# Recurrence inputs and spatial values projected with 512 moving columns in place of 256

### Which function is being tuned?

```python
for l in range(DEPTH):                       # DEPTH = 2
    h = rmsnorm(x, norm_g[l])
    proj = h @ w_in[l]                       # contraction over 1024
    (a_q, a_k, a_v, a_gate, b_u, b_v, b_gate,
     c_q, c_f, c_i, c_gate, merge) = jnp.split(proj, SPLIT_IDX, axis=-1)
    ...
    out_b = spatial_gating(jax.nn.gelu(b_u), jax.nn.gelu(b_v), ...) * jax.nn.silu(b_gate)
    f = lb + (1.0 - lb) * jax.nn.sigmoid(fr) # fr = c_f
    oc = hgrn2_chunkwise(c_q, 1.0 - f, c_i, jnp.log(f))
    ...
    x = x + jnp.sum(gates * mixed, axis=2) @ w_out[l]
```

### Which lines change?

The units of `ci` and `bv` are now halves of the contraction (512 rows x 512 columns) instead of halves of the columns. A job takes one block of 128 tokens and moves 512 columns through: 24 matmuls of 512 columns, the first 12 with the first unit and the last 12 with the second. All four jobs of a pair need both units, so the second unit's high part has a place of its own (`w_hi_aside`), and the order of the units, the phases in which units are split (`PREP`) and the steps of the recurrence's second visit (heads 2 and 3) are set anew.

```diff
-         + [(k, p) for p in range(2) for k in ("cf", "cq", "ci")]
+         + [("cf", 0), ("cq", 0), ("ci", 0), ("ci", 1), ("cf", 1), ("cq", 1)]
...
+WIDE = [(UNITS.index((k, 0)), UNITS.index((k, 1))) for k in ("ci", "bv")]
+for _a, _b in WIDE:
+    JOBS_TO[_a] = JOBS_TO[_b]
+ASIDE = [b for _, b in WIDE]
+PREP = {FIRST[UNITS[u - 1]]: u for u in range(1, NU + 1) if UNITS[u % NU] not in (("ci", 1), ("cq", 1), ("bv", 1), ("ag", 1))}
+PREP.update({FIRST[("ci", 0)] - 1: UNITS.index(("ci", 1)), FIRST[("cf", 1)] + 1: UNITS.index(("cq", 1)),
+             FIRST[("bv", 0)] - 1: UNITS.index(("bv", 1)), FIRST[("ag", 0)] + 1: UNITS.index(("ag", 1))})
...
-STEPS = (dict(block_diffs4=10, block_exp4=10, block_ops=11, first_exps=12, first_ops=13, first=13, second_exps=14,
-              first_taken=14, second_ops=15, last_exp=16, last_ops=17, second=17, second_taken=18, carry_exp=19,
-              decayed=20, khat=21),
...
+STEPS = (dict(clamp=8, forget=8, keys=9, block_diffs4=10, block_exp4=10, block_ops=11, first_exps=12, first_ops=13, first=13, second_exps=14,
+              first_taken=14, second_ops=15, last_exp=16, last_ops=17, second=17, second_taken=18, last=18,
+              last_taken=19, carry_exp=19, decayed=20, khat=21),
+         dict(clamp=18, forget=20, keys=21, block_diffs4=24, block_exp4=25, block_ops=26, first_exps=27, first_ops=28, first=28, second_exps=29,
+              first_taken=29, second_ops=30, last_exp=31, last_ops=31, second=31, second_taken=32, last=32,
+              last_taken=33, carry_exp=33, decayed=34, khat=34))
...
+        WHX = [at(f"w_hi_aside{o}", [P, KT * UC], r, f32r) for o, r in enumerate((r_brl + 16 * KB, r_sg))]
...
                     if kind in ("ci", "bv"):
-                        for b in range(2):
-                            tok = slice((2 * t + b) * P, (2 * t + b + 1) * P)
-                            for k in range(KT):
-                                last = three(bank[:, b * UC:(b + 1) * UC], ah[:, k, tok], al[:, k, tok],
-                                             wh[:, k, :], wl[:, k, :], k == 0, k == KT - 1)
+                        first = layer * NU + u - i
+                        tok = slice((2 * i + t) * P, (2 * i + t + 1) * P)
+                        for k in range(KT):
+                            v = first + k // 4
+                            if n == FIRST[(kind, 0)] and k == 4:
+                                pe.wait_ge(w_lo, v + 1)
+                                pe.wait_ge(w_lo_vec, v + 1)
+                            c = slice(k % 4 * T, (k % 4 + 1) * T)
+                            last = three(bank[:, :], ah[:, k, tok], al[:, k, tok], hi_of(v)[:, c], WLO[:, slot(v), c],
+                                         k == 0, k == KT - 1)
...
-                    v = layer * NU + JOBS[n][0] + 1 if n < NJ and JOBS[n][1] == 0 else 0
+                    v = layer * NU + PREP.get(n, -NU)
                     early = n <= FIRST[("cf", 0)] or n < NJ and JOBS[n][0] >= UNITS.index(("merge", 0)) - 1
                     if 1 < v < LAST_OUT and early:
                         split_lo(v)
                     due = 1 < v < LAST_OUT and not early
                     for f, *a in phase[n]:
-                        if due and (f in (normalise, bounds, gate_product, diffs)
+                        if due and (f in (normalise, bounds, gate_product)
+                                    or f is diffs and n == STEPS[1]["block_ops"]
                                     or f is operands and n == STEPS[1]["second_ops"]):
                             split_lo(v)
                             due = False
```

More of the change, by code:

```diff
@@ L64 @@
 LEVELS = 5
-STEPS = (dict(block_diffs4=10, block_exp4=10, block_ops=11, first_exps=12, first_ops=13, first=13, second_exps=14,
-              first_taken=14, second_ops=15, last_exp=16, last_ops=17, second=17, second_taken=18, carry_exp=19,
-              decayed=20, khat=21),
-         dict(block_diffs4=24, block_exp4=25, block_ops=26, first_exps=27, first_ops=28, first=28, second_exps=29,
-              first_taken=29, second_ops=30, last_exp=31, last_ops=31, second=32, second_taken=33, carry_exp=34,
-              decayed=35, khat=35))
+STEPS = (dict(clamp=8, forget=8, keys=9, block_diffs4=10, block_exp4=10, block_ops=11, first_exps=12, first_ops=13, first=13, second_exps=14,
[4 more added lines that the diff above has]
+              last_taken=33, carry_exp=33, decayed=34, khat=34))
 MASKS = 4 * (LEVELS + 1)
@@ L174, in build @@
         TP = at("product", [P, 2, T], r_at)
-        ST = at("state", [P, 2, 3, P], region(3))
+        ST = at("state", [P, 2, 3, P], r_st := region(3))
         r_sg = region(4)
@@ L181, in build @@
         TT = at("full", [P, 2, T], r_tt := region(4))
-        KS = at("k_groups_swapped", [P, T], r_tt + 2 * KB)
+        KS = at("k_groups_swapped", [P, T], r_st)
+        WHX = [at(f"w_hi_aside{o}", [P, KT * UC], r, f32r) for o, r in enumerate((r_brl + 16 * KB, r_sg))]
         CST = at("consts", [P, NC_], region(NC_ * 4 / KB))
@@ L344, in jobs_to, with hi_turn, hi_of, hi_user @@
             return v // NU * NJ + JOBS_TO[v % NU]
+        def hi_turn(v):
+            layer, u = divmod(v, NU)
+            return layer * (NU - len(ASIDE)) + u - sum(a < u for a in ASIDE)
+        def hi_of(v):
+            if v % NU in ASIDE:
+                return WHX[ASIDE.index(v % NU)][:, :]
+            return WHI[:, hi_turn(v) % WB, :]
+        def hi_user(v):
+            return max(w for w in range(v) if w % NU not in ASIDE and hi_turn(w) == hi_turn(v) - WB)
         def raw_of(v):
@@ L367, in unit_load @@
                 return (buf, w(MG + n * D + p * UC, UC))
-            c0 = {"q": AQ, "ag": AG, "cf": CF, "cq": CQ, "ci": CI, "bv": BV, "bu": BU, "bg": BG, "cg": CG}[kind]
+            if kind in ("ci", "bv"):
+                c0 = CI if kind == "ci" else BV
+                rows = w_in[layer, i * T:(i + 1) * T, c0:c0 + T]
+                return (raw_of(v).rearrange("p (k c) -> p k c", c=T), rows.rearrange("(k p) c -> p k c", p=P))
+            c0 = {"q": AQ, "ag": AG, "cf": CF, "cq": CQ, "bu": BU, "bg": BG, "cg": CG}[kind]
             return (buf, w(c0 + i * UC, UC))
@@ L384, in hi_part @@
                 return WOH[o // 2][:, k, o % 2 * UC:o % 2 * UC + UC]
-            return WHI[:, v % WB, :].rearrange("p (k c) -> p k c", c=UC)[:, k, c]
+            return hi_of(v).rearrange("p (k c) -> p k c", c=UC)[:, k, c]
         def lo_part(v, half):
@@ L508, in operands @@
                     kind, i = UNITS[u]
-                    wh = WHI[:, (layer * NU + u) % WB, :].rearrange("p (k c) -> p k c", c=UC)
+                    wh = hi_of(layer * NU + u).rearrange("p (k c) -> p k c", c=UC)
                     wl = WLO[:, slot(layer * NU + u), :].rearrange("p (k c) -> p k c", c=UC)
@@ L689, in state_updates @@
                     pe.wait_ge(khT_evac, upto(khT_evac, p + 1))
-                    evacuated(pe, FIRST[("ci", p)] + 1, layer)
+                    evacuated(pe, FIRST[("ci", 1)] + 1, layer)
                     for hh in range(2):
@@ L765, in program @@
                         hooks[at_["first"]].append((level, p, lev))
-                    for lev in (2, 3, 4):
+                    for lev in (2, 3):
                         hooks[at_["second"]].append((level, p, lev))
+                    hooks[at_["last"]].append((level, p, LEVELS - 1))
                     for step, f in ((0, transpose_khat), (1, state_updates), (2, recurrent_out), (4, transpose_heads)):
                         hooks[at_["khat"] + step].append((f, p))
-                hooks[20].append((transpose_spatial,))
+                hooks[19].append((transpose_spatial,))
                 for ct in range(4):
-                    hooks[(25, 26, 27, 29)[ct]].append((spatial, ct))
+                    hooks[(25, 27, 27, 29)[ct]].append((spatial, ct))
                 def out_tokens():
@@ L861, in split_hi @@
                     act.wait_ge(pj_done, jobs_to(LAST_OUT - 3))
-                elif v >= WB:
-                    act.wait_ge(pj_done, jobs_to(v - WB))
+                elif v % NU == ASIDE[1]:
+                    act.wait_ge(lev_done, counted(v // NU)(lev_done, 1))
+                elif v >= WB and v % NU not in ASIDE:
+                    act.wait_ge(pj_done, jobs_to(hi_user(v)))
                 for half in range(2):
@@ L940, in evac @@
                         dst, fn = (VC, ACT.Copy) if kind == "ci" else (GV, ACT.Gelu_apprx_tanh)
[L941 to L945, removed]
+                        tb = 2 * i + t
+                        act.activation(dst[:, tb, :], src, fn, scale=RT[:, tb:tb + 1]).then_inc(done, 1)
                 def values():
@@ L1143, in program @@
                 for p, at_ in enumerate(STEPS):
-                    phase[FIRST[("cf", p)] + 2].append((forget, p))
+                    phase[at_["forget"]].append((forget, p))
                     phase[at_["block_exp4"]].append((block4_exp, p))
@@ L1175, in program @@
                         continue
```

(9 more changed lines are left out.)

### What does the profiler show before the change?

One profiled execution on the slowest core, in us unless ns is written; L12 is line 12 of the kernel. 1 busy time (PEld: TensorE's weight loads), 2 busy tenths in 40 slices (PEclk: granted clock), 3 DMA queues, 4 the chain that ended last, 5 costly groups with the idle time before them and its releaser, 6 DMA issues.

```text
span 1009.2 us, 15921 instructions
## 1 busy us (share of the span) xinstructions
PE 994.2 (99%) x6678; PEld 840.3 (83%) x6678; DVE 627.0 (62%) x868; ACT 500.1 (50%) x837; POOL 286.6 (28%) x144
## 2 busy tenths in 40 slices
PE   8999999999999999999999999999999999999997
PEld 7788998888888888888888989987788888888886
DVE  6989966898435353536538798498863535353652
ACT  6975676655523233223366866566365333333333
POOL 1232115324223232314112111172233222223330
PEclk9999999999999999999999999999999999999999
DMA  7522122222123232323253222222132323232602
GB/s 237 165 84 79 50 85 84 84 78 91 39 89 109 82 122 84 105 84 125 84 140 121 64 66 84 85 84 74 54 111 58 118 70 111 76 112 84 201 1 83
DMA packets 93432, 94.73 MB, mean 94 GB/s; under 512 B 2273, under 2 KB 91569, under 8 KB 93361
## 3 DMA queue, kind: packets, MB, share of 16 engines
q1 hardware_dynamic: 93232, 93.68, 30.1%
q10 hardware_dynamic: 128, 0.04, 0.0%
HBM read 91.62 MB, written 2.10 MB: 93 GB/s over the span
## 4 chain that ended last, share of the span: by engine, by line
PE 86%; DVE 9%; ACT 2%; issue 2%; DMA 0%; SPq 0%; DVEq 0%; ACTq 0%
PE pj L530 25%; PE pj L531 25%; PE pj L532 25%; PE mx L530 1%; PE mx L531 1%; PE mx L532 1%; ACT probs L983 1%; PE mx L737 1%; DVE w_lo L1312 1%; DVE decay_cum L1515 1%; PE mx L704 1%; PE mx L676 1%; DVE rope_cos L1457 1%; PE mx L630 1%; PE mx L707 1%
## 5 line engine op out<-in xcount | busy, mean ns | idle before, releaser
L1199 POOL TENSOR_TENSOR w_lo<-w_raw,w_hi 128x1024 fp32r<-128x1024 f32 (+1 forms) x89 | 198.2, 2227 | 556.7 <-ACT w_hi L854 556.5
L530 PE MATMUL pj<-h_hi,w_hi 128*128 128x512 f32 x832 | 328.5, 395 | 1.0 <-issue 1.0
L531 PE MATMUL pj<-h_lo,w_hi 128*128 128x512 f32 x832 | 324.8, 390 | 1.9 <-issue 1.9
L532 PE MATMUL pj<-h_hi,w_lo 128*128 128x512 f32 x832 | 324.8, 390 | 0.7 <-issue 0.7
L854 ACT ACTIVATE w_hi<-w_raw 128x1024 fp32r<-128x1024 f32 (+1 forms) x179 | 159.0, 937 | 171.0 <-PE pj L532 170.8
L1312 DVE TENSOR_TENSOR w_lo<-w_raw,w_hi 128x1024 fp32r<-128x1024 f32 (+1 forms) x90 | 172.6, 1918 | 76.9 <-ACT w_hi L854 76.7
L530 PEld LDWEIGHTS pj<-h_hi,w_hi 128*128 128x128 f32 x832 | 156.6, 188 | 35.4 <-issue 3.7
L531 PEld LDWEIGHTS pj<-h_lo,w_hi 128*128 128x128 f32 x832 | 156.6, 188 | 33.5 <-issue 2.2
L532 PEld LDWEIGHTS pj<-h_hi,w_lo 128*128 128x128 f32 x832 | 156.6, 188 | 33.1
L1422 DVE TENSOR_TENSOR merge_gate<-pj,rstd 128x512 f32<-128x512 f32 x48 | 33.2, 692 | 172.9 <-PE pj L532 172.9
L972 ACT ACTIVATE merge_gate<-merge_gate,small 128x512 f32<-128x512 f32 x48 | 34.3, 715 | 82.8 <-DVE merge_gate L1422 82.8
(11 more groups left out here) (273 smaller groups left out, 1415.2 us busy)
## 6 DMA issues: line engine op xcount, KB each, us to landing
w_raw<-in_w_in SPq DMA_DIRECT2D x61, 1024.0 KB, 5.5
w_raw<-in_w_branch SPq DMA_DIRECT2D x24, 512.0 KB, 3.4
w_raw<-in_w_out SPq DMA_DIRECT2D x6, 1024.0 KB, 5.2
x_tokens<-in_x SPq DMA_DIRECT2D x4, 512.0 KB, 6.9
w_raw_last<-in_w_out SPq DMA_DIRECT2D x2, 1024.0 KB, 7.9
sp_w_rows<-in_sp_w SPq DMA_DIRECT2D x2, 512.0 KB, 5.7
out<-out_low SPq DMA_DIRECT2D x4, 256.0 KB, 2.0
out<-out_high SPq DMA_DIRECT2D x4, 256.0 KB, 2.3
```

The costliest lines, as they stand in the source:

```text
L530: pe.matmul(bank, wh, ah, start=first, stop=False)
L531: pe.matmul(bank, wh, al, start=False, stop=False)
L532: return pe.matmul(bank, wl, ah, start=False, stop=final)
L1199: return pool.tensor_tensor(out=dst, in0=full, in1=hi.bitcast(f32), op=ALU.subtract)
```

### What were the times without the change?

| what | us |
|---|---|
| median of three runs | 1013.23 (1011.62 to 1013.28) |
| the profiled execution | 1010.99 |
| its span | 1009.2 |
| TensorE busy in the span | 994.2 (99%) |
| VectorE busy | 627.0 (62%) |
| ScalarE busy | 500.1 (50%) |
| longest waits of TensorE for VectorE | 1.9 (the start), 1.1 (key blocks, layer 0) |
| layer 1: first matmul of the first `ci` job | 563.01 |
| layer 0: first matmul of job 16 | 112.00 |
| layer 0: VectorE evacuates job 14 (`query_c`) | 113.60 |

### What did the forecast say?

TensorE, busy 99% of the span, was taken to bound the kernel; 1013.2 - 5.1 (matmul pace) + 9.5 (recurrence-input waits) + 4 (query unit) - 1.1 (key blocks) gave about 1020 us; predicted 1019 us, range 1007 to 1026.

### What happened to the run time?

Change in run time: +2.5%.

The changed kernel takes 1037.91 us (median of four runs, 1037.0 to 1039.14), the kernel before 1012.42 us (four runs, 1010.44 to 1013.28). The ratio is 1.0251, with a 95% interval of 1.0238 to 1.0264: slower by about 25.5 us. The profiled execution of the changed kernel took 1037.63 us, its span is 1035.8 us, 26.6 us over that of before.

A forecast was written before the change was run, and what follows sets the result against it.

The forecast's parts named there:

- The pace of the wide matmuls: TensorE: 768 narrow matmuls become 384 wide ones at 0.227 us against 0.240, saving 5.1 us, all on the path.
- The wait in the middle of the first recurrence-input job: TensorE waits after 12 matmuls for the second unit's low part: 5.7 us, and 3.8 us in layer 1.
- The wait for the last query unit: End of phase 15, split one job before use, VectorE already late: 0 to 4 us a layer, likeliest 2.
- The values' and gates' later splits: Later weight splits for values and gates: claimed to have several us of room.
- the wait for the key blocks: A 1.1 us wait in the kernel before, claimed to go.

### Why was the prediction wrong in size and right in direction?

The main cause of the slowdown is that the change puts two weight splits on TensorE's path behind other work of VectorE: the second recurrence-input unit, needed in the middle of the first wide job, and the last query unit, needed one job after it is split. With the first of these needs taken away (the jobs read the first unit twice) the kernel took 1025.82 us in place of 1037.91; with the query unit split one phase earlier, 1029.24 us; with both, 1014.6 us, against 1012.66 us for the kernel before on the same chip. So 23.3 of the 25.5 us belong to those two deadlines.

- The pace of the wide matmuls: forecast at 0.227 us each, measured 0.228 us where nothing waits, against 0.120 us for a narrow one of half the columns. The 5.1 us of gain were there, and were outweighed.
- The wait in the middle of the first recurrence-input job, because VectorE's scans come ahead of the split: forecast 5.7 and 3.8 us, measured 5.6 and 3.7 us. This step was right; in layer 0, though, GpSimd's half of that split was itself ready 2.0 us after TensorE had stopped, which the forecast did not look at.
- The wait for the last query unit: this is a term that was mis-sized. The prediction put it at 0 to 4 us a layer, likeliest 2. It was 7.0 us in layer 1 and some 0.3 us in layer 0 (too short for the list of waits), against 4 in the sum. VectorE had the normalisation, the level copies, an evacuation, four operand products and two differences ahead of the split, and one of these products took 2.84 us where its like take 0.68, while GpSimd made its own half of the next split. In layer 0 these products took 0.68 us each, and a stop of 3.0 us two jobs ahead, with its slow clock, held TensorE back; which of the two kept the wait short was not separated (with the first deadline taken away, the same stop stood there and a wait of 1.6 us came).
- The clock: the prediction priced each wait at its own length, and this is the term that was left out. Behind the 5.6, 3.7, 7.0 and 3.0 us in which TensorE stood, its granted clock read 0.50 or 0.51 (the 1.2 GHz level) in windows behind them, and the matmuls there followed each other in 0.43 us instead of 0.23: 8.1 us by the starts of the matmuls. With the first deadline taken away the same place ran at a granted clock of 1.00. The Trainium skill, in "TensorE: Matmul & The Clock Gate", section "What's actually happening", says that "the default state is throttled, and activity releases the throttle"; the trace agrees, in that each slow stretch lies behind a stop and ends while the matmuls run on.
- The steps of the recurrence's second visit, moved one phase ahead: not priced. TensorE waits 4.8 us in all for the transposed heads, which it did not before. Putting the steps back, on top of taking both deadlines away, took 3.4 us of these waits away, but a stop of 2.1 us came elsewhere, and the time went only from 1014.6 to 1013.36 us, with intervals that overlap. What this term is worth by itself stays open.
- The stop of 3.0 us in the first job of the second forget unit, layer 0: not foreseen. It stands at the same matmul in the changed kernel and in every variant. Two weight loads move 378 GB/s there, which looked like the reason; with one load issued a job later the DMA engines were idle (share 0.01) and the stop was still 2.4 us long. In all six traces a 16 KB block of the DMA queue that the page calls "instruction" (by the number of its blocks, one for 257 matmuls and weight loads, TensorE's own program) lands in this stop, 1.35 to 1.54 us before TensorE goes on. That points to it as the cause; no run tested it.
- The values' and gates' later splits were said to have room, and the wait for the key blocks was said to go: both held.

In sum the forecast of 1019 us had the mechanism of the slowdown and left out what a wait costs behind its end, and it took VectorE's lateness at the second deadline for less than a third of what it was in layer 1. By the changed kernel's trace the missing 19 us are about 8.1 (slow clock), 3.0 (query unit), 4.8 (transposed heads) and 3.0 (the stop in the second forget unit); a slow start of 3.0 us in that execution and a stop of the kernel before that is gone, 3.5 us with its slow clock, nearly cancel.

### What carries over to other kernels?

A change that makes an operand needed earlier has to be read in the program order of the engine that makes it: here the query unit's split had its input ten microseconds early and sat behind other work of VectorE, and moving it by one phase gave back 8.7 us. The other engines that share in the operand have to be looked at too: in layer 0 GpSimd's half of the recurrence inputs' split was late by 2.0 us of its own. Each of the four stops of TensorE of 3 us and more in the changed kernel cost more than its length, by 1.6 to 2.4 us, so removing four stops is worth more than the list of waits says. And a gain of 13 ns a wide matmul over 384 of them (5.1 us) is spent by one late split.

### What did the runs show of the hardware that was not expected?

A wait of 3 to 7 us is followed by three to five microseconds at half clock even in a kernel whose TensorE is otherwise busy for 97% of the span. Waits of 1.7 us for the transposed heads had no such tail: the job behind one of them, at 284.64, goes on with the pace of the full clock. Between the two it went either way: behind a stop of 1.9 us the kernel before ran at a granted clock of 0.50 for 3.1 us, and behind one of 2.1 us, in the run with both deadlines taken away and the old steps, the matmuls kept the full pace.

VectorE is held up beside GpSimd: the product that took 2.84 us began at 625.17, and GpSimd's half of a split ran from 625.02 to 627.46, as the two timelines of the changed kernel show. GpSimd's 2.44 us are near the 2.40 us that such halves take there.

```profile
625.17 2.84 DVE L1594 TENSOR_TENSOR level_ops<-query_c,decay 128x512 f32<-128x512 f32 x1
...
625.02 2.44 POOL L1229 TENSOR_TENSOR w_lo<-w_raw,w_hi 128x1024 fp32r<-128x1024 f32 x1 [3.37 <-ACT w_hi L887]
```

The Trainium skill, in "GPSIMD Engine Reference", section "1. Specifications", names contention between GpSimd and VectorE's instructions that read two inputs from the on-chip memory; the product is one of these, and the 2.84 us against 0.68 us agree with it.

A stop of TensorE can belong to a place in its program: the third matmul of the first job of the second forget unit, in layer 0, came 2.4 to 3.3 us late in all six traces of the changed kernel and its variants, with the DMA engines full or idle. Each time a 16 KB block of the queue that the page calls "instruction" landed 1.35 to 1.54 us before TensorE went on, and the same holds for three stops of 1.9 to 2.2 us in layer 1, one of them in the kernel before. Such a stop is written "issue" or put down to another engine in the list of waits; that the block is its cause is inferred, not tested.
